# Weight sums of the first MLP matrix: from VectorE to GpSimd

### What does this kernel compute?

```python
proj = hp @ w_in[l]
...
def short_conv(x, buf, w):
    L = x.shape[1]
    xp = jnp.concatenate([buf.astype(x.dtype), x], axis=1)
    y = sum(xp[:, j:j + L] * w[j] for j in range(CONV_W))
    return jax.nn.silu(y), xp[:, -(CONV_W - 1):]
...
h = layer_norm(DEEP_ALPHA * h + mix @ w_o, ln1_g, ln1_b)
f = jnp.square(jax.nn.relu(h @ w_ff1)) @ w_ff2
return layer_norm(DEEP_ALPHA * h + f, ln2_g, ln2_b)
```

### What was edited?

The function `add_parts` goes from VectorE's list to GpSimd's. There it stands behind the low part of the weight two units further on: GpSimd's list is low part 4, sums 2, low part 5, sums 3, and so on up to low part 11, sums 9, low part 12. The waits, the buffer and SyncE's list are the same.

```diff
         low(Tile(1, 1, False))
-        with pool.Fori(2, SK_UNIT // 2) as i:
+        with pool.Fori(2, CONV_UNITS // 2) as i:
+            for k in range(2):
+                low(Tile(i, k, True))
+                add_parts(Tile(i, k - 2, True))
+        with pool.Fori(CONV_UNITS // 2, SK_UNIT // 2) as i:
             for k in range(2):
                 low(Tile(i, k, True))
...
+        def add_parts(u):
+
+            pool.wait_ge(parts_moved, u.n * 128 - 192)
+            for number, (to, a, b, op) in enumerate(SUM_STEPS):
+                if number:
+                    pool.wait_ge(parts_summed, u.n * 4 - 8 + number)
+                pool.tensor_tensor(parts[:, to, :, :], parts[:, a, :, :], parts[:, b, :, :], op).then_inc(parts_summed, 1)
...
-        def add_parts(u):
-
-            dve.wait_ge(parts_moved, u.n * 128 - 192)
-            for number, (to, a, b, op) in enumerate(SUM_STEPS):
-                if number:
-                    dve.wait_ge(parts_summed, u.n * 4 - 8 + number)
-                dve.tensor_tensor(parts[:, to, :, :], parts[:, a, :, :], parts[:, b, :, :], op).then_inc(parts_summed, 1)
...
         with dve.Fori(1, CONV_UNITS // 2 - 1) as i:
             for k in range(2):
                 step(Tile(i, k, True))
-                add_parts(Tile(i, k, True))
```

### What did one profiled run look like?

How to read it: one execution, slowest core, us unless ns; L and a number is a source line. 1 busy time by engine, 2 the same in 40 slices (tenths; PEclk the granted TensorE clock), 3 DMA queues, 4 the chain that set the end, 5 groups by cost and what they waited for, 6 DMA issues and landing times.

```text
span 2678.3 us, 50349 instructions
## 1 busy us (share of the span) xinstructions
PE 2539.7 (95%) x18020; PEld 2418.8 (90%) x18020; DVE 1780.7 (66%) x3515; ACT 1296.7 (48%) x2918; POOL 491.8 (18%) x1201
## 2 busy tenths in 40 slices
PE   4899999996899999999799999999999999999996
PEld 4799998996788888888699899999999999999996
DVE  7665541003676776676568977867986886886897
ACT  4422241123345544445354665556575556576552
POOL 4301112213355555655200000000000000000000
PEclk9899999998899999999899999999999999999998
DMA  5368734224344334444369874445455444556442
GB/s 197 134 204 250 251 115 98 81 88 138 95 116 123 102 98 116 117 117 109 112 234 306 302 269 137 134 148 177 145 164 178 134 145 152 177 163 186 141 135 90
DMA packets 256725, 413.55 MB, mean 154 GB/s; under 512 B 81428, under 2 KB 165588, under 8 KB 253716
## 3 DMA queue, kind: packets, MB, share of 16 engines
q1 hardware_dynamic: 236964, 408.85, 48.8%
q10 hardware_dynamic: 19584, 2.36, 0.6%
HBM read 307.81 MB, written 103.33 MB: 154 GB/s over the span
## 4 chain that ended last, share of the span: by engine, by line
PE 74%; DVE 6%; DMA 2%; issue 2%; ACT 1%; SPq 1%; ACTq 1%; POOLq 0%; POOL 0%; DVEq 0%
PE a_inv L148 5%; PE a_inv L149 5%; PE a_inv L150 5%; PE a_fr L148 5%; PE a_fr L150 5%; PE a_fr L149 5%; PE a_wide_prod_pair L148 5%; PE a_wide_one_one L148 5%; PE a_wide_one_one L150 5%; PE a_wide_one_one L149 5%; PE a_wide_prod_pair L150 4%; PE a_wide_prod_pair L149 4%; PE a_wide_prod_pair L2039 2%; PE a_fr L1916 1%; PE a_wide_one_one L2001 1%
## 5 line engine op out<-in xcount | busy, mean ns | idle before, releaser
L1215 ACT ACTIVATE c_w_hi<-c_raw 128x512 fp32r<-128x512 f32 x672 | 423.5, 631 | 420.1 <-PE a_fr L150 191.5
L1316 DVE TENSOR_TENSOR c_w_lo<-c_raw,c_w_hi 128x512 fp32r<-128x512 f32 x672 | 465.2, 693 | 220.6 <-ACT c_w_hi L1215 216.6
L148 PE MATMUL a_inv<-c_t_hi,c_w_hi 128*128 128x348 f32 (+1 forms) x984 | 318.3, 323 | 6.8 <-DVE c_w_lo L1316 4.4
L148 PE MATMUL a_fr<-c_t_hi,c_w_hi 128*128 128x348 f32 (+1 forms) x984 | 316.7, 322 | 2.9 <-DVE c_w_lo L1316 2.8
L149 PE MATMUL a_inv<-c_t_lo,c_w_hi 128*128 128x348 f32 (+1 forms) x984 | 316.3, 321 | 0.0
L150 PE MATMUL a_inv<-c_t_hi,c_w_lo 128*128 128x348 f32 (+1 forms) x984 | 316.0, 321 | 0.0
L150 PE MATMUL a_fr<-c_t_hi,c_w_lo 128*128 128x348 f32 (+1 forms) x984 | 315.4, 321 | 0.0
L149 PE MATMUL a_fr<-c_t_lo,c_w_hi 128*128 128x348 f32 (+1 forms) x984 | 315.2, 320 | 0.0
L2724 POOL TENSOR_TENSOR b_lane_t<-b_lane_a,b_lane_n 128x60 f32<-128x60 f32 (+24 forms) x558 | 163.9, 294 | 191.3 <-DMA b_lane_a<-scratch_at_lanes 149.0
L148 PEld LDWEIGHTS a_inv<-c_t_hi,c_w_hi 128*128 128x128 f32 x984 | 185.5, 189 | 9.1 <-DVE c_w_lo L1316 5.7
L148 PEld LDWEIGHTS a_fr<-c_t_hi,c_w_hi 128*128 128x128 f32 x984 | 184.9, 188 | 4.2 <-DVE c_w_lo L1316 4.0
(11 more groups left out here) (343 smaller groups left out, 5966.9 us busy)
## 6 DMA issues: line engine op xcount, KB each, us to landing
c_raw<-scratch_w_sum SPq DMA_DIRECT2D x192, 512.0 KB, 3.7
c_raw<-in_w_ff SPq DMA_DIRECT2D x144, 512.0 KB, 3.6
scratch_proj<-a_row SPq DMA_DIRECT2D x22, 1152.0 KB, 5.9
a_parts<-in_w_ff SPq DMA_DIRECT2D x32, 512.0 KB
scratch_w_sum<-a_parts SPq DMA_DIRECT2D x32, 512.0 KB
c_parts<-in_w_ff SPq DMA_DIRECT2D x64, 256.0 KB, 4.0
scratch_w_sum<-c_parts SPq DMA_DIRECT2D x64, 256.0 KB, 5.5
b_qkv<-scratch_proj SPq DMA_DIRECT2D x18, 768.0 KB, 6.1
```

What stands on the lines that cost most here:

```text
L148: pe.matmul(out, w_hi, x_hi, start=first, stop=False)
L1215: act.activation(w_hi[:, number % 2, ks, :], raw[:, p, ks, :], ACT.Copy).then_inc(w_hi_done, 1)
L1316: dve.tensor_tensor(w_lo[:, number % 2, ks, :], raw[:, p, ks, :], w_hi[:, number % 2, ks, :].bitcast(F32), ALU.subtract).then_inc(w_lo_don ...
```

### How long did it take before?

| | |
|---|---|
| time, median of three | 2682.71 us |
| time of the profiled execution | 2680.04 us |
| its span, first to last instruction | 2678.3 us |
| TensorE busy | 2539.7 us (95%) |
| VectorE busy | 1780.7 us (66%) |
| ScalarE busy | 1296.7 us (48%) |
| GpSimd busy | 491.8 us (18%) |
| granted TensorE clock, mean | 0.978 of full speed |
| the sums on VectorE (L741) | 32 of them, 1225 ns each (median), first start 168.8 us, last 338.1 us |

### What happened to the run time?

Slower: a run takes 1.4% more time than it did.

The changed kernel took 2718.9 us (median of four, 2716.79 to 2722.19) against 2682.68 us for the kernel before beside it: ratio 1.0138, 95% interval 1.0124 to 1.0153, slower by 36 us. The profiled execution took 2716.79 us, its span is 2715.0 us (before 2678.3).

A forecast was written before the change was run, and what follows sets the result against it. TensorE sets the pace, but the one-buffer round of about 24 us has no slack; seven rounds growing some 4.7 us lag 33 us, delaying unit 12's low part about 21.5 us: 2682.7 + 21.5 = 2704 us, range 2693 to 2711.

The forecast's parts named there:

- TensorE sets the pace there, and less work for VectorE buys nothing: Where the change acts: TensorE busy 60.00 of 60.00 us, so taking 4.9 us per unit from VectorE gains nothing by itself.
- Four sums take about 9.7 us on GpSimd, 4.7 more a round: Buffer's round: 2.36 us an add against 1.23, so seven rounds lose 33 us and the last sums end near 377.
- The low part behind the sums in GpSimd's list makes the delay: GpSimd's list: unit 12's low part (2.4 us) comes behind the last sums, near 380, delaying TensorE about 21.5 us.
- The delay builds up from about the ninth unit on: TensorE's units: the delay of about 21.5 us was to build up from about unit 9.
- Nothing later waits for anything but the shifted work, so it isn't won back: Behind the delayed product: later work only shifts, so the whole 21.5 us stays in the kernel's time.
- The strongest other way, transfers 3 us shorter a round: Way to no loss: with traffic spaced out, load and stores take some 3 us less per round; time about 2683 us.
- The 7 us that the low part was said to have in hand: Unit 12's low part, made at 351.08, its product able to begin at 358.27; a lag near 7 us would cost nothing.

### Why was the prediction wrong in size?

The prediction said 2704 us (2693 to 2711), slower by 21.5 us. The kernel got slower by 36 us, to 2718.9. The mechanism forecast was the right one; two of its terms were too small: the price of the sums on GpSimd, taken as if VectorE never slowed them, and the time behind the shifted work, put at nothing.

**Main cause.** The sums lengthen the round of one buffer (load, sum, store, next load), which has no slack, and the lag reaches the low parts that TensorE needs. The round went from 23.6 to 29.4 us, seven rounds from 165.5 to 206.1 us. The product of unit 12, the first whose low part stands behind the last sums, began at 386.4 in place of 358.1 us; counted from the same point of the work, the first pass of convolution 2, that is 31.1 us later. With only two of the four sums on GpSimd, so that they take 4.9 us as before, TensorE no longer waits for low parts and the kernel took 2683.7 us (ratio to before 1.0013). With the sums left on VectorE but twice as long, 10.0 us, it took 2713.2 us, and the stretch from that first pass to the next stage ("the projection" below) was 30.1 us longer, where the change's is 30.7. The duration in the round decides, not the engine.

**TensorE sets the pace there, and less work for VectorE buys nothing: right.** TensorE was busy 60.00 of 60.00 us before. With two of the sums on GpSimd, VectorE was freed of all its sums and the round no longer than before: the projection took 483.3 us against 482.8.

**Four sums take about 9.7 us on GpSimd, 4.7 more a round: right when GpSimd is alone, too low otherwise.** They take 9.8 us in six of the eight groups. This step failed first: the 2.36 us of an add were read from adds that VectorE did not slow, and used for all rounds. In the second round the sums ran beside the three passes of a convolution that read two arrays each. An add then took up to 4.39 us, the three passes 13.34 us against 7.29 undisturbed, and the group 16.15 us. The first group took 10.71. Together that is 7.2 us more lag, and with the 4.8 us more of each of seven rounds (33.7) it makes 40.9 us, against 40.6 measured and 33 forecast. With the low part behind the last sums taking 3.35 us and not 2.4, product 12 came 31.1 us later than before, where 21.5 were forecast. With the convolution's passes cut to 64 columns, the second group took 10.73 us, seven rounds 197.8 us, product 12 came 20.1 us later than before, near the forecast, and the kernel took 2702.1 us. The size varies: in a second trace of the change the second group took 14.68 us, product 12 came 23.9 us later and the projection was 24.4 us longer.

What the Trainium skill says, "SBUF — State Buffer", section "Who interferes with whom", bears on this: a VectorE instruction with two inputs in SBUF contends with a GpSimd instruction that reads SBUF, since its second input comes through the read interface that both share. The trace agrees: an add and a pass each take about 4.4 us when they run side by side, 2.4 us alone, nearly as if they took turns. For the sums alone, the Trainium skill's "GPSIMD Engine Reference", section "Engine selection", gives about half of VectorE's speed for operations of two inputs; here it was 2404 ns (median) against 1225 ns.

**The low part behind the sums in GpSimd's list makes the delay: half right.** In the change's trace each low part from unit 7 on starts the moment the sums end, and the last ends at 386.35. But this order is not needed for the loss. With all these low parts made by VectorE, the kernel still took 2713.5 us and the projection was 30.2 us longer: ScalarE waited, 139.6 us in seven waits, for row stores that stand in SyncE's list behind the late loads of quarters, and so made the high parts and read out the products late. In the change's own trace it waits for them as long, 137.9 us, and has the high part of unit 12 ready at 379.0, only 4 us before the last sums end. The prediction had seen one of two ways by which the lag arrives; with the first closed, product 12 began 7.2 us sooner, but the second took this back behind it.

**The delay builds up from about the ninth unit on: too late.** The first wait came before unit 7 (unit 8 in a second trace). With the convolution's passes cut, so that the second round was hardly disturbed, it came before unit 9, as forecast.

**Nothing later waits for anything but the shifted work, so it isn't won back: not won back, but more was lost.** This is the second step that failed, a term put at nothing. What lies behind the projection took 2049.4 and 2050.4 us in two traces of the change, 2040.6 in the one of before: 8.8 and 9.8 us more. That is as much as the price of the sums missed in the first trace (projection 30.7 us longer and not 21.5), and more than it missed in the second (24.4). In the stretch where the layer's second half begins the granted clock was 0.89 and 0.87 (before 0.92), that is more time at the lower level of 1.2 GHz. It is not the lag: with two of the four sums on GpSimd, where the projection ended as before, it was 2047.7 us and 0.89 there, and with the sums twice as long on VectorE, with the whole lag, 2042.7 us and 0.92. Mere chance is unlikely, as far as eight traces tell: the long time stands in all four in which GpSimd's list has both the low parts and sums, the short one in the four others, and with two of the sums there the kernel was 4.2 us slower than before (ratio 1.0002 to 1.0024) without any lag. What in the program brings the lower clock stays open. So of the 36 us, some 24 to 31 are the round's (two traces), and the remaining 5 to 12 go with that clock or can't be parted from the executions' spread.

**The strongest other way, transfers 3 us shorter a round: did not happen.** Load to sums took 10.6 us, stores to next load 7.6, against 11.1 and 7.9 before: 0.8 us less in the last round and not 3. The 7 us that the low part was said to have in hand count from its start; made, it lay ready 4.6 us ahead of its product.

### What carries over to other kernels?

An operation off the critical engine can still sit in a loop of transfers through one buffer; add up the loop, compare it with the unit of the engine that sets the pace (here 23.6 against 22.9 us), and count what is added as many times as the loop runs. When work goes from VectorE to GpSimd, price it twice: with GpSimd alone, and beside the VectorE passes of two inputs that it will meet. An in-order list of transfers carries a lag to everything behind it, so moving one consumer away does not free the others.

### What had not been expected of the hardware

- An add on GpSimd and a convolution pass on VectorE, both with two inputs, hold each other up almost fully: 2.4 us each alone, about 4.4 us each side by side. One-input VectorE passes suffer too beside GpSimd: the 1.31 us first pass of a convolution took up to 3.12 us beside a low part.
- With a wait of 2.6 to 5.0 us before each unit, TensorE's granted clock was 0.90 over 300 to 360 us, where it had been 1.00 without waits. Within the projection this cost little more, it seems: TensorE still had to wait for each next low part, and from product 12 to the next stage it took 279.2 us (279.6 before).
- Over the eight traces the stretch behind the projection has two lengths, 2041 to 2043 and 2047 to 2050 us, that go with a granted clock of 0.92 to 0.93 or 0.87 to 0.89 at the start of the layer's second half. The long one goes with low parts and sums both in GpSimd's list, which ends long before; why is not shown.
